# Sixteen of 256 row fetches moved into the choice of experts, and the wait for the gate stores put five blocks later

### What is the reference?

```python
q = (xn @ wq).reshape(bsz, s, PEER_HEADS, 2, PEER_HALF)
sub = jnp.einsum('bshpd,hpnd->bshpn', q, subkeys)
s_top, i_top = lax.top_k(sub, PEER_TOPK)
cand = s_top[..., 0, :, None] + s_top[..., 1, None, :]
cand_idx = i_top[..., 0, :, None] * N_KEYS + i_top[..., 1, None, :]
best, pos = lax.top_k(cand, PEER_TOPK)
expert = jnp.take_along_axis(cand_idx, pos, axis=-1)
gate = jax.nn.softmax(best, axis=-1)
...
a = gelu(einsum('td,ted->te', xb, u_tab[eb]))
y = einsum('te,ted->td', gb * a, v_tab[eb])
```

### What does the change do?

Sixteen row fetches (`EARLY`) are issued by GpSimd in four groups of four, after its part of the units `("wq", 7)`, `("wq", 9)`, `("wq", 11)` and `("wq", 13)`. VectorE uses them up at the start of heads 4 to 7. The row norm of the last 128 tokens and the indices are made earlier, the indices head by head. Past the gate stage a block uses 5/4 rows on average in place of 2; the down products keep their 150 rows. The wait for the gate stores moves from block 118 to block 123.

```diff
+EARLY = 4 * NGATHER
-LOAD_AT = NEXP - 10
+LOAD_AT = NEXP - 5
 def rows_until(slot):
-    up = min(slot, GATE_UPS) + 2 * max(min(slot, NEXP - FIRST_GATE_UP) - GATE_UPS, 0)
-    ...
+    ups = NEXP - FIRST_GATE_UP
+    after = min(slot, GATE_UPS) + max(min(slot, ups) - GATE_UPS, 0) * 5 // 4
+    rest = 2 * HS - EARLY - GATE_UPS - (ups - GATE_UPS) * 5 // 4
+    return EARLY + after + min(max(slot - ups, 0) * rest // (NEXP - 4), rest)
 # GpSimd
+            def bring_row(row):
+                pool.wait_ge(s("index_made"), row % HS // SEL + 1)
+                if row >= NGATHER:
+                    pool.wait_ge(s("rows_used"), row - NGATHER + 1)
+                pool.indirect_dma_start(...)
             for u, (k, n, _) in enumerate(units[:LOW_BY_DVE]):
                 ...
                 pool.tensor_tensor(WL[:, u % NW, 0:m], ...).then_inc(s("w_lo"), 1)
+                for g in range(EARLY // NGATHER):
+                    if u == unit_at[("wq", 2 * (3 + g) + 1)]:
+                        if g == 0:
+                            for i in range(8):
+                                wait_full(pool, ("hn", i))
+                            pool.wait_ge(s("row_root"), 1)
+                        for row in range(g * NGATHER, (g + 1) * NGATHER):
+                            bring_row(row)
-            for row in range(2 * HS):
-                ...
+            for row in range(EARLY, 2 * HS):
+                bring_row(row)
 # ScalarE: the square and the root of the row norm move from behind part 15 to part 5
+                    if hp == 5:
                         ...
 # VectorE
                 for h in range(PH):
+                    if h == 3:
+                        row_state()
+                    if h >= 4:
+                        for row in range((h - 4) * NGATHER, (h - 3) * NGATHER):
+                            use_row(row)
                     best_of_part(2 * h)
                     ...
+                    if h >= 2:
+                        index_head(h - 2)
...
 # the row norm, and gidx for all heads at once, are gone from the end of the choice
+                index_head(PH - 2)
+                index_head(PH - 1)
+                dve.tensor_copy(ggate[:, :], sel[:, 2, NTD, :]).then_inc(s("gates_copied"), 1)
```

More of the change, by code:

```diff
@@ L84, in rows_until @@
 def rows_until(slot):
-    up = min(slot, GATE_UPS) + 2 * max(min(slot, NEXP - FIRST_GATE_UP) - GATE_UPS, 0)
-    downs = max(slot - (NEXP - FIRST_GATE_UP), 0)
-    rest = 2 * HS - (GATE_UPS + 2 * (NEXP - FIRST_GATE_UP - GATE_UPS))
-    return up + min(downs * rest // (NEXP - 4), rest)
+    ups = NEXP - FIRST_GATE_UP
+    after = min(slot, GATE_UPS) + max(min(slot, ups) - GATE_UPS, 0) * 5 // 4
+    rest = 2 * HS - EARLY - GATE_UPS - (ups - GATE_UPS) * 5 // 4
+    return EARLY + after + min(max(slot - ups, 0) * rest // (NEXP - 4), rest)
 def slot_after_row(row):
@@ L878, in _ @@
                       allow_small_or_imprecise_dtypes=True).then_inc(s("iota_made"), 1)
+            def bring_row(row):
+                pool.wait_ge(s("index_made"), row % HS // SEL + 1)
+                if row >= NGATHER:
+                    pool.wait_ge(s("rows_used"), row - NGATHER + 1)
+                pool.indirect_dma_start(out=gathered[:, row % NGATHER, :], out_offset=None,
+                                        in_=(u_rows if row < HS else v_rows)[:, :],
+                                        in_offset=bass.IndirectOffsetOnAxis(ap=gidx[:, row % HS:row % HS + 1], axis=0)
+                                        ).then_inc(s(f"row_landed{row % NGATHER}"), 16)
             for u, (k, n, _) in enumerate(units[:LOW_BY_DVE]):
@@ L907, in _ @@
                                    ALU.subtract).then_inc(s("w_lo"), 1)
-            for i in range(8):
-                wait_full(pool, ("hn", i))
-            pool.wait_ge(s("index_made"), 1)
-            for row in range(2 * HS):
[L914 to L919, removed]
+                for g in range(EARLY // NGATHER):
[8 more added lines that the diff above has]
+                bring_row(row)
         @block.scalar
@@ L1230, in choose_experts @@
                                            ACT.Copy).then_inc(frees(("hn", i)), 1)
[L1231 to L1237, removed]
+                    if hp == 5:
+                        for i in range(8):
+                            wait_read(act, ("hn", i))
+                        act.activation(x_junk, h_nat[:, NTD, :], ACT.Square,
+                                       accum_out=nst[:, 0:1]).then_inc(s("act_link"), 1)
+                        act_links[0] += 1
+                        act.wait_ge(s("act_link"), act_links[0])
+                        root(nst[:, 1:2], nst[:, 0:1], D, "row_root")
                 sub(2 * PH - 1)
@@ L1764, in sum_picked, with row_state, index_head @@
                                       hot[:, h % 2, :, :, :], AX_X, ALU.add).then_inc(s("summed"), 1)
+                def row_state():
+                    dve.wait_ge(s("row_root"), 1)
+                    link(dve.reciprocal(nst[:, 2:3], nst[:, 1:2]))
+                    dve.wait_ge(s("gain_row_landed"), 16)
+                    dve.scalar_tensor_tensor(out=x_nat[:, :], in0=h_nat[:, NTD, :], scalar=nst[:, 2:3], in1=gain_row,
+                                             op0=ALU.mult, op1=ALU.mult).then_inc(s("x_nat_made"), 1)
+                def index_head(h):
+                    dve.wait_ge(s("summed"), h + 1)
+                    at = slice(h * SEL, (h + 1) * SEL)
+                    dve.scalar_tensor_tensor(out=gidx[:, at], in0=sel[:, 0, NTD, at], scalar=float(N_KEYS),
+                                             in1=sel[:, 1, NTD, at], op0=ALU.mult, op1=ALU.add).then_inc(
+                                                 s("index_made"), 1)
                 norm(3, 6, "norm2")
                 for h in range(PH):
+                    if h == 3:
[3 more added lines that the diff above has]
+                            use_row(row)
                     best_of_part(2 * h)
@@ L1828, in use_row @@
                 if row == 0:
-                    dve.wait_ge(s("x_nat_made"), 2)
+                    dve.wait_ge(s("x_nat_made"), 1)
+                if row == HS:
+                    dve.wait_ge(s("gates_copied"), 1)
                 if row < HS:
```

### What does the profiler show before the change?

One profiled execution on the slowest core, in us unless ns is written; L12 is line 12 of the kernel. 1 busy time (PEld: TensorE's weight loads), 2 busy tenths in 40 slices (PEclk: granted clock), 3 DMA queues, 4 the chain that ended last, 5 costly groups with the idle time before them and its releaser, 6 DMA issues.

```text
span 2493.3 us, 29206 instructions
## 1 busy us (share of the span) xinstructions
PE 2247.4 (90%) x10793; PEld 1915.2 (77%) x10793; DVE 1482.6 (59%) x2593; ACT 905.3 (36%) x1310; POOL 897.5 (36%) x499
## 2 busy tenths in 40 slices
PE   7585979999979869698999989999996899999999
PEld 4473748888847656476999989999996788888887
DVE  4944041110040247643377899998975888888887
ACT  3136232222233323333333445555532333333332
POOL 2753314444413313132456632222344333333331
PEclk8777989999988979899999999999998999999999
DMA  4210213333322212122444458999999999999996
GB/s 139 58 43 1 77 50 96 92 100 96 89 69 72 68 34 60 42 76 76 144 136 127 133 193 262 299 308 297 299 340 325 378 365 370 364 380 369 371 371 252
DMA packets 260329, 462.70 MB, mean 186 GB/s; under 512 B 120891, under 2 KB 172508, under 8 KB 260060
## 3 DMA queue, kind: packets, MB, share of 16 engines
q1 hardware_dynamic: 124924, 301.44, 35.7%
q0 software_dynamic: 36864, 134.23, 14.9%
q10 hardware_dynamic: 98400, 25.17, 4.5%
HBM read 406.77 MB, written 54.00 MB: 185 GB/s over the span
## 4 chain that ended last, share of the span: by engine, by line
PE 75%; issue 9%; DVE 7%; POOL 3%; ACT 2%; DMA 2%; another core or an unknown queue 1%; SPq 0%; DVEq 0%; POOLq 0%; ACTq 0%
PE bank L396 23%; PE bank L400 23%; PE bank L399 23%; PE bank L728 3%; POOL WL L906 3%; DMA wraw<-in_peer_u 2%; DVE xn L1619 1%; DVE m L1618 1%; POOL cacc L900 1%; PE bank L433 1%; PE bank L698 1%; PE bank L490 1%; PE bank L670 0%; ACT sc L1008 0%
## 5 line engine op out<-in xcount | busy, mean ns | idle before, releaser
L396 PE MATMUL bank<-XH,WH 128*128 128x384 f32 (+1 forms) x1984 | 744.1, 375 | 95.8 <-POOL WL L906 25.7
L906 POOL TENSOR_TENSOR WL<-wraw,WH 128x1024 fp32r<-128x1024 f32 (+1 forms) x201 | 515.2, 2575 | 839.3 <-ACT WH L937 839.2
L399 PE MATMUL bank<-XL,WH 128*128 128x384 f32 (+1 forms) x1984 | 728.0, 367 | 0.0
L400 PE MATMUL bank<-XH,WL 128*128 128x384 f32 (+1 forms) x1984 | 727.8, 367 | 0.0
L937 ACT ACTIVATE WH<-wraw 128x1024 fp32r<-128x1024 f32 (+1 forms) x414 | 434.6, 1055 | 537.4 <-PE bank L396 406.5
L396 PEld LDWEIGHTS bank<-XH,WH 128*128 128x128 f32 x1984 | 380.5, 192 | 151.9 <-issue 87.9
L399 PEld LDWEIGHTS bank<-XL,WH 128*128 128x128 f32 x1984 | 381.3, 192 | 38.9 <-issue 1.7
L400 PEld LDWEIGHTS bank<-XH,WL 128*128 128x128 f32 x1984 | 379.9, 192 | 40.4
L1822 DVE TENSOR_TENSOR WL<-wraw,WH 128x1024 fp32r<-128x1024 f32 x213 | 260.7, 1224 | 131.7 <-ACT WH L937 131.3
L396 PE MATMUL bank<-WH,GH 128*128 128x512 f32 x768 | 305.0, 397 | 6.9 <-issue 6.9
L916 POOL DMA_INDIRECT hT<-in_peer_u_rows,gidx x128 | 172.2, 1346 | 382.5 <-DVE gdot L1831 359.4
(11 more groups left out here) (269 smaller groups left out, 2588.9 us busy)
## 6 DMA issues: line engine op xcount, KB each, us to landing
wraw<-in_peer_u SPq DMA_DIRECT2D x128, 512.0 KB, 4.9
wraw<-in_peer_v SPq DMA_DIRECT2D x128, 512.0 KB, 7.5
activations<-ac SPq DMA_DIRECT2D x128, 192.0 KB, 4.1
gate_matrices<-Gs ACTq DMA_DIRECT2D x6, 4096.0 KB, 38.4
ar<-activations SPq DMA_DIRECT2D x128, 192.0 KB, 4.6
gr<-gate_matrices SPq DMA_DIRECT2D x128, 192.0 KB, 6.0
wraw<-in_w_gate SPq DMA_DIRECT2D x22, 512.0 KB, 3.9
wraw<-in_w_up SPq DMA_DIRECT2D x22, 512.0 KB, 3.6
```

The lines of the kernel that those rows point to most:

```text
L396: mm = pe.matmul(out, wh, xh, start=first, stop=False)
L399: pe.matmul(out, wh, xl, start=False, stop=False)
L400: return pe.matmul(out, wl, xh, start=False, stop=last)
L906: pool.tensor_tensor(WL[:, u % NW, 0:m], wraw[:, u % NR, 0:m], WH[:, u % NW, 0:m].bitcast(F32), ALU.subtract).then_inc(s("w_lo"), 1)
```

### How long did it take before?

| what | before |
|---|---|
| time, median of 3 (lowest to highest) | 2490.66 us (2487.03 to 2492.47) |
| profiled execution, its time / its span | 2494.91 us / 2493.3 us |
| TensorE matmul busy | 2247.4 us, 90% of the span |
| VectorE busy | 1482.6 us, 59% |
| GpSimd busy | 897.5 us, 36% |
| mean granted TensorE clock | 0.94 |
| HBM read / written | 406.77 MB / 54.00 MB |

### Did it help?

New time over old: 1.0167, so slower.

The change made the kernel slower: 2532.93 us (median of 4, 2529.62 to 2534.29) against 2491.56 us before (median of 4, 2487.03 to 2493.07), a ratio of 1.0167 with a 95% interval of 1.0151 to 1.0183. The profiled execution took 2529.62 us, its span is 2528.1 us, 34.8 us over the span before. The profiled execution after the change was the quickest of its four, and the profiled one before it was slower than its median; so the two spans show a little less than the 41 us between the medians.

The account below looks back on a forecast made before the run. It took DMA engines to bound the stage past the gates, and TensorE to have no slack in the choice of experts. Terms: +50 + 8 - 28 - 5 = +25 us, giving 2515 us, range 2494 to 2535 us.

Parts of the forecast that it names:

- Four stalls of 12 to 13 us, 50 us, because a fetch waits for VectorE's row 0: In the choice of experts, GpSimd's held fetches delay a `WL`, so TensorE stands four times: +50 us.
- The forecast's chain behind the start of row 0: In the choice, four rows at 1.22 us, one more fetch at 1.35 and the `WL` at 2.6 precede TensorE's restart.
- A lower clock behind each stall, 8 us: In the choice of experts, a lower clock behind each of four TensorE stalls costs 2 us apiece: +8 us.
- 28 us less past the gates: Past the gate stage, sixteen rows fewer and the later wait cut 121 us to about 93: -28 us.
- 24 us for the rows: Past the gate stage, sixteen rows fewer are 8.4 MB, worth 24 us at 350 GB/s.
- 4 for the wait: Past the gate stage, the later wait for the gate stores brings the 24 us of the rows to 28.
- The row norm leaves the end of the choice, 5 us: At the end of the choice of experts, where VectorE finishes last, moving the row norm away saves 5 us.
- VectorE's rows, 4.9 us a head, fit into its 6.40 us of idle time: In the choice of experts, VectorE's 4.9 us of rows per head fit its 6.40 us of idle time.

### Why the kernel became slower, and where the forecast was right and wrong

**The main cause.** The early fetches stand in GpSimd's stream ahead of a `WL` tile that TensorE needs at once, and the fifth, ninth and thirteenth of them wait for VectorE to begin its next head (the first waits for the first index). VectorE ends a head 17.5 us after it has the head's last scores (1320.9 to 1338.4 us), and TensorE has used up the blocks that were split ahead before that (at 1334.9 us); then come one row, four fetches and the `WL`, 10.5 us more. TensorE stood 12.2, 14.0, 14.0 and 14.0 us, 54.3 us in all, in a choice of experts in which it had no idle time before, and its clock, down from 1.00 to a mean of 0.90, cost 8.3 us more: the choice grew from 219.4 to 282.0 us. With only the position of the fetches changed, five units later, the kernel took 2488.2 us in place of 2532.9. With VectorE's row work cut to 64 columns and the fetches left in place the stalls were still 47.5 us, and the kernel took 2522.0 us; with both it took 2463.9 us and TensorE did not wait at all in the choice. So it is where the fetches stand, and not that there are any.

The forecast was 2515 us, in a range of 2494 to 2535, slower with a chance of 0.83. Its steps:

- *Four stalls of 12 to 13 us, 50 us, because a fetch waits for VectorE's row 0.* Right in mechanism; they measured 54.3 us. The forecast's chain behind the start of row 0 was four rows, one fetch of 1.35 us and the `WL`, 8.8 us; it measured 10.5 us. VectorE's rows followed each other at 1.14 us, but the second fetch, which began 0.06 us after the last row, took 1.97 us, and two more of 0.94 us each, with 0.3 us between, came only after that. With the row work cut to 64 columns the four fetches took 0.94 to 0.95 us each and the stalls were 11.9 us on average.
- *A lower clock behind each stall, 8 us.* Right: TensorE was busy for 227.71 us in the choice in place of 219.40, 8.3 us more. The forecast named no row for its 2 us a stall.
- *28 us less past the gates.* Right in sum: 27.0 us, from 120.3 to 93.3, with TensorE's 88.69 us of work as the floor. Of its two terms, 24 us for the rows and 4 for the wait, the first was a little high and the second low: with the wait put back at the earlier block the stage took 101.4 us, so the rows are 18.9 us and the wait 8.1; in the kernel before the later wait alone gave 4.6 us, which leaves 22.4 for the rows. The stage varies by some 2 us between profiles of the same code, so that the sum came out within 1 us is in part luck.
- *The row norm leaves the end of the choice, 5 us.* This step failed: from the last scores to the first one-hot product the kernel lost 1.4 us. Moving the norm alone took that way from 60.5 us to 57.6, and the kernel before with only the later wait, where the norm stands as it was, took 59.8 us: the move is worth 2 to 3 us. And the last head has four rows and an index ahead of its picks. They took VectorE from 1475.1 to 1486.4 us, with scores of part 14 ready at 1472.2, because two rows took 3.40 and 3.41 us and the index 2.38 us beside GpSimd's `WL`. With the row work cut to 64 columns the way from the last scores to the transposes of the picks is 46.6 us, as it is with the norm alone moved, in place of 49.9. The forecast put rows at 1.22 us everywhere and counted the norm's gain without what takes its place.
- *VectorE's rows, 4.9 us a head, fit into its 6.40 us of idle time.* This held only in the three heads in which GpSimd waited or issued fetches beside the rows. With the fetches later both engines work at once in two of the four heads, four rows and the index before them take 11.3 us (1324.82 to 1336.10 us, in the first head that has rows), and VectorE becomes the engine that all wait for. That is why the better placement got back to 2488 us and not to 2464, the time with the row work cut to 64 columns.

By stages, from the first scores on, the kernel lost 36.9 us where the forecast had 25: 6.4 us of the difference lie at the end of the choice, 4.6 in the stalls and their clock, 1.0 past the gates. Of the rest of the 17.9 us between 2515 and 2532.9, some 4.5 us is that the medians lie 41.4 us apart where the stages of the two profiled executions give 36.9; no stage accounts for it. The last 1.5 us is that the forecast rounded down from a median before of 2490.66 us, which is 2491.56 with one more execution.

The Trainium skill, "SBUF — State Buffer", section "Who interferes with whom", says that a VectorE instruction with two inputs in SBUF contends with a GpSimd instruction that reads SBUF, and that whichever comes first holds the shared ports for its whole length. The trace agrees: a row (two SBUF inputs) of 1.22 us took 3.40 us beside a `WL`, about the row and the rest of one `WL` of 2.4 us that had begun ahead of it.

### What carries over to other kernels?

In an engine's stream a wait is as costly as what stands behind it: before putting optional early work between two tiles that a full engine needs, find the time at which its releaser comes, and place the work behind that. Here the same fetches five units later were worth 45 us. And the idle time of an engine is not free room for work that its neighbour can hold up, as a row of 1.22 us took 3.4 here: price it with the neighbour running, then look whether it still fits.

### What did the runs show of the hardware?

- VectorE's multiply and sum over 128 x 1024 float32 took 1.22 us alone and 3.40 to 3.42 us where a GpSimd subtraction was under way when it was due.
- Short VectorE work is hit as well: an index of 128 x 16 took 0.17 us beside a waiting GpSimd and 2.38 us beside a working one. The subtractions are held up in turn: two `WL` of 2.4 us each took 7.69 us beside VectorE's one-hot product (2.29 us), that index and a row.
- The issue of an indirect fetch on GpSimd took 0.94 us, and 1.97 us where it began 0.06 us after a VectorE row. In the gate stage of the kernel before, all 41 fetches that began while VectorE made a `WL` (1.22 us) or used a row took 1.68 to 1.97 us, and the 25 others 0.94 us.
- The last 4 MB gate store landed in 60.4 and 61.1 us with the rows and the wait of before, in 82.0 us with the later wait alone, in 48.6 us with 16 rows fewer alone, and in 39.5 to 51.3 us with both, in four kernels. So a wait placed later can meet a store that lands later.
